# Expert matrices loaded as contiguous halves instead of every second 8 KB run

## What was changed

The rows of a gate, up or down matrix are dealt to the partitions in another order. Before, partition p held consecutive rows of the whole matrix, and a half took the first or second part of each partition's run: 8 KB taken, 8 KB left, over 2 MB. Now a half is the upper or lower half of the matrix, 1 MB in one run, and partition p holds consecutive rows of that half, again 8 KB. The two transposes read their source with the step that fits: 4 elements in place of 8 for the gathered tokens, 2 in place of 4 for the product. The path for experts with more than 128 tokens keeps the old order and so gets a transpose of its own.

```diff
--- before.py
+++ after.py
@@ -612,9 +612,9 @@
                 n, kind = UNITS_OF[i]
                 l, e, h = n // NE, n % NE, int(kind[1])
                 if kind[0] == "D":
-                    src = moe_w_down[l, e].rearrange("(p h k) d -> h p (k d)", p=P, h=2)
+                    src = moe_w_down[l, e].rearrange("(h p k) d -> h p (k d)", p=P, h=2)
                 else:
-                    src = (moe_w_gate if kind[0] == "G" else moe_w_up)[l, e].rearrange("(p h k) f -> h p (k f)", p=P, h=2)
+                    src = (moe_w_gate if kind[0] == "G" else moe_w_up)[l, e].rearrange("(h p k) f -> h p (k f)", p=P, h=2)
                 sp.dma_start(raw[i % SLOTS][:, :], src[h]).then_inc(unit_loaded[i % SLOTS], 16)
 
             def clear_rows():
@@ -1777,6 +1777,14 @@
                     last = nc.tensor.transpose(dst[:, k * P:(k + 1) * P], by_k[:, k, :], ident[:, :])
                 return last
 
+            def halves_to_columns(dst, src):
+
+                by_half = src[:, :].rearrange("p (h q k) -> p h k q", h=2, q=P)
+                for k in range(KD):
+                    last = nc.tensor.transpose(dst[:, k * P:(k + 1) * P], by_half[:, 2 * k // KD, k % (KD // 2), :],
+                                               ident[:, :])
+                return last
+
             pe.wait_ge(consts, 1)
             pe.wait_ge(vec_loaded, 16 * 3)
             pe.wait_ge(c_spread, 2)
@@ -1971,7 +1979,7 @@
                 pe.wait_ge(xg_loaded[n % 2], 16 * (n // 2 + 1))
                 if n:
                     pe.wait_ge(xT_ready, n)
-                strided_to_columns(PT, xg[n % 2]).then_inc(b_T, 1)
+                halves_to_columns(PT, xg[n % 2]).then_inc(b_T, 1)
 
             def gate_unit(n, kind):
 
@@ -2027,10 +2035,17 @@
                             last = mm(LATE_SUM[t][:, cols], spread_T[t][:, e, :], y_o[e][:, cols], start=e == 0, stop=e == 1)
                     last.then_inc(late_summed, 1)
 
-            def act_transpose(dst=PM):
+            def act_transpose():
+                by_half = act_r[:, :].rearrange("p (h s q) -> p h q s", h=2, s=P)
+                for q in range(KF):
+                    last = nc.tensor.transpose(PM[:, q * P:(q + 1) * P], by_half[:, 2 * q // KF, q % (KF // 2), :],
+                                               ident[:, :])
+                return last
+
+            def extra_act_transpose():
                 by_q = act_r[:, :].rearrange("p (s q) -> p q s", q=KF)
                 for q in range(KF):
-                    last = nc.tensor.transpose(dst[:, q * P:(q + 1) * P], by_q[:, q, :], ident[:, :])
+                    last = nc.tensor.transpose(BANK[0][:, q * P:(q + 1) * P], by_q[:, q, :], ident[:, :])
                 return last
 
             def down_block(n):
@@ -2092,7 +2107,7 @@
                                 last = mm(BANK[1], xT_x[:, q, :], up_x[:, q, :], start=q == 0, stop=q == KD - 1)
                             last.then_inc(m["pe"], 1)
                             pe.wait_ge(m["dve"], 3 * j + 3)
-                            act_transpose(BANK[0]).then_inc(m["pe"], 1)
+                            extra_act_transpose().then_inc(m["pe"], 1)
                             pe.wait_ge(m["act"], 3 * j + 3)
                             for half in range(2):
                                 for q in range(KF):
```

## What the kernel has to compute

```python
def rmsnorm(x, g):
    xf = x.astype(jnp.float32)
    y = xf * lax.rsqrt(jnp.mean(xf * xf, axis=-1, keepdims=True) + EPS)
    return (y * g.astype(jnp.float32)).astype(x.dtype)
...
def routed_experts(hf, expert_id, gate, w_gate, w_up, w_down):
...
    def run_block(args):
        xblk, e = args
        a = xblk @ w_gate[e]
        b = xblk @ w_up[e]
        return (jax.nn.silu(a) * b) @ w_down[e]

    yb = lax.map(run_block, (xb, blk_expert)).reshape(n_rows, d)
    out = jax.ops.segment_sum(yb * buf_gate[:, None], buf_tok, num_segments=t_tok + 1)
    return out[:t_tok]

def hier_moe(h, w_gr, b_gr, w_er, b_er, w_gate, w_up, w_down):
...
    gate = g_w * jax.nn.softmax(top_v, axis=-1)
    expert_id = g_sel[:, None] * EXPERTS_PER_GROUP + top_i.astype(jnp.int32)
    y = routed_experts(hf, expert_id, gate, w_gate, w_up, w_down)
    return y.reshape(bsz, s, d)
...
    for l in range(DEPTH):
        mod = c_act @ w_ada[l] + b_ada[l]
        sh_m, sc_m, g_m, sh_f, sc_f, g_f = [m[:, None, :] for m in jnp.split(mod, 6, axis=-1)]
        h = rmsnorm(x, norm_mix_g[l]) * (1 + sc_m) + sh_m
...
        x = x + g_m * y
        h = rmsnorm(x, norm_ffn_g[l]) * (1 + sc_f) + sh_f
        y = hier_moe(h, w_group_router[l], b_group_router[l], w_expert_router[l],
                     b_expert_router[l], moe_w_gate[l], moe_w_up[l], moe_w_down[l])
        x = x + g_f * y
    return rmsnorm(x, final_norm_g)
```

## The kernel as it stood

| | us |
|---|---|
| time, median of 3 runs | 1718.58 |
| lowest and highest | 1716.01, 1718.76 |
| span of the profiled execution, first to last instruction | 1711.7 |
| TensorE matmuls busy | 1624.6 (95%) |
| VectorE busy | 1522.1 (89%) |
| ScalarE busy | 1037.9 (61%) |
| TensorE in the chain that ended last | 89% of the span |

### Its profile

How to read it: one execution, slowest core, us unless ns; L and a number is a source line. 1 busy time by engine, 2 the same in 40 slices (tenths; PEclk the granted TensorE clock), 3 DMA queues, 4 the chain that set the end, 5 groups by cost and what they waited for, 6 DMA issues and landing times.

```text
span 1711.7 us, 20220 instructions
## 1 busy us (share of the span) xinstructions
PE 1624.6 (95%) x7870; PEld 1350.8 (79%) x7870; DVE 1522.1 (89%) x1212; ACT 1037.9 (61%) x865; POOL 440.8 (26%) x225
## 2 busy tenths in 40 slices
PE   3999999998999999999999989899999999999992
PEld 3787777887788888888888869788888888888881
DVE  5898977467899999999999988899999999999997
ACT  7521113225777777777777634587777777777762
POOL 2122222223235332222322100014523232222310
PEclk9899999998999999999999999899999999999996
DMA  9799643306999999999999875399999999999986
GB/s 353 229 351 350 238 153 114 153 37 238 408 351 384 383 385 387 387 384 379 384 391 389 324 290 224 118 341 375 386 380 390 383 387 387 379 387 388 382 314 259
DMA packets 130906, 552.89 MB, mean 323 GB/s; under 512 B 28357, under 2 KB 47329, under 8 KB 81657
## 3 DMA queue, kind: packets, MB, share of 16 engines
q1 hardware_dynamic: 97514, 503.30, 77.2%
q0 software_dynamic: 18432, 33.60, 5.2%
q10 hardware_dynamic: 14864, 14.69, 2.5%
HBM read 534.69 MB, written 50.37 MB: 342 GB/s over the span
## 4 chain that ended last, share of the span: by engine, by line
PE 89%; DVE 6%; ACT 3%; DMA 2%; issue 1%; POOL 0%; SPq 0%; DVEq 0%; ACTq 0%
PE ps L1983 13%; PE ps L1986 13%; PE ps L1990 13%; PE ps L2000 7%; PE ps L2003 7%; PE ps L2007 6%; PE ps L1825 3%; PE ps L1826 3%; PE ps L1827 3%; PE ps L1777 3%; PE ps L2033 2%; PE ps L1955 2%; PE ps L1957 1%; PE ps L2133 1%; PE ps L1956 1%; PE ps L1858 1%
## 5 line engine op out<-in xcount | busy, mean ns | idle before, releaser
L1582 DVE TENSOR_TENSOR unit_low<-unit,unit_high 128x2048 fp32r<-128x2048 f32 x384 | 856.8, 2288 | 5.1 <-ACT unit_high L1060 5.1
L1060 ACT ACTIVATE unit_high<-unit 128x2048 fp32r<-128x2048 f32 x384 | 735.5, 1915 | 60.6 <-DMA unit<-in_moe_w_up_dram 21.5
L838 POOL DMA_INDIRECT expert_rows<-y_out,assignment x64 | 224.8, 3513 | 780.4 <-DVE y_out L1611 757.3
L1983 PE MATMUL ps<-unit_high,block_columns_high 128*128 128x512 f32 x1024 | 280.6, 396 | 4.5 <-ACT block_columns_high L982 4.5
L1990 PE MATMUL ps<-unit_high,block_columns_low 128*128 128x512 f32 x1024 | 274.4, 390 | 0.7 <-DVE block_columns_low L1587 0.7
L1986 PE MATMUL ps<-unit_low,block_columns_high 128*128 128x512 f32 x1024 | 274.5, 390 | 0.1
L1986 PEld LDWEIGHTS ps<-unit_low,block_columns_high 128*128 128x128 f32 x1024 | 192.2, 188 | 41.6 <-DVE unit_low L1582 0.5
L1990 PEld LDWEIGHTS ps<-unit_high,block_columns_low 128*128 128x128 f32 x1024 | 192.1, 188 | 41.4 <-DVE block_columns_low L1587 1.2
L1983 PEld LDWEIGHTS ps<-unit_high,block_columns_high 128*128 128x128 f32 x1024 | 188.1, 189 | 40.9 <-ACT block_columns_high L982 5.4
L2000 PE MATMUL ps<-unit_high,act_columns_high 128*128 128x512 f32 x512 | 143.3, 402 | 1.8 <-ACT act_columns_high L1079 1.8
L1079 ACT ACTIVATE act_columns_high<-ps 128x512 fp32r<-128x512 f32 x64 | 38.3, 599 | 172.3 <-PE ps L2033 172.3
(11 more groups left out here) (247 smaller groups left out, 1959.9 us busy)
## 6 DMA issues: line engine op xcount, KB each, us to landing
unit<-in_moe_w_gate_dram SPq DMA_DIRECT2D x128, 1024.0 KB, 7.8
unit<-in_moe_w_up_dram SPq DMA_DIRECT2D x128, 1024.0 KB, 7.4
unit<-in_moe_w_down_dram SPq DMA_DIRECT2D x128, 1024.0 KB, 8.4
cond_w<-in_w_ada_dram SPq DMA_DIRECT2D x80, 512.0 KB, 5.9
y_in<-expert_rows SPq DMA_DIRECT2D x16, 1024.0 KB, 7.1
x_rows<-in_x_dram SPq DMA_DIRECT2D x8, 1024.0 KB, 9.8
cond_w<-in_w_ada_dram SPq DMA_DIRECT2D x8, 1024.0 KB, 11.0
in_w<-in_w_in_even_dram ACTq DMA_DIRECT2D x12, 512.0 KB, 9.5
```

The costliest lines, as they stand in the source:

```text
L838: g.indirect_dma_start(out=y_dram[l], out_offset=bass.IndirectOffsetOnAxis(ap=index, axis=0), in_=src[:, :], in_offset=None, bounds_check= ...
L1060: a.activation(high[k][:, :], raw[i % SLOTS][:, :], ACT.Copy).then_inc(unit_high, 1)
L1582: v.tensor_tensor(low[i % SLOTS][:, :], raw[i % SLOTS][:, :], high[k][:, :].bitcast(F32), ALU.subtract)\
L1983: mm(dst, xT_hi[:, q, :], high[k][:, cols], start=q == 0, stop=False)
```

## Expected

TensorE, busy 80.00 us of 80 us, was taken to pace the routed-expert stages. Gathered rows 0 to -2 us, product -1 to +1 us and starts 0 to -4.5 us summed to about -1 us: 1717.5 us, range 1709 to 1726.

## Measured

New time over old: 1.0033, so close to no change.

The kernel became slower: 1723.55 us (1722.20 to 1724.95) against 1718.01 us (1715.95 to 1719.67), medians of six runs each. That is 5.5 us, a ratio of 1.0033 with a 95% interval of 1.0022 to 1.0045.

What follows compares the result with a forecast made beforehand.

Steps and rivals of the forecast that it cites:

- the reason given for the slow side: Dense loads in routed-expert stages moving only 373 instead of 387 GB/s: 38 us more, about 1756 us; slower had chance 0.21.
- TensorE sets the pace: In the routed-expert stages TensorE is busy 80.00 us of 80 us at full granted clock and paces them.
- The step of a transpose is worth nothing: Gathered-row and product transposes: 99 ns each at step 8, 95 ns at step 4, so the step seems worth nothing.
- The term of the sum for the gathered rows: 512 gathered-row transposes going from step 8 to 4: 0 to -2 us, from 4 ns each if the step's.
- The product's transposes, from step 4 to 2: 256 product transposes at step 2, with no row: the same 4 ns either way, -1 to +1 us.
- Dense loads change little: Routed-expert loads keep their bytes and transfers; one landing sooner brings no earlier next one, as TensorE frees its slot.
- A gain at the starts of up to 4.5 us: First blocks of a layer: quicker landings could cut TensorE's 4.5 us wait on a conversion, five pieces; 0 to -4.5 us.
- The 21.5 us that the prediction took for ScalarE's wait for units: ScalarE's 21.5 us waiting for units, which quicker landings could give back, lies behind TensorE except in a layer's first blocks.

## Looking back

### Why the prediction was wrong

The forecast was 1717.5 us with no change as the likeliest; the kernel went to 1723.55 us, 0.33% slower. The time lay inside the range of 1709 to 1726 us, but the direction was wrong, and so was the reason given for the slow side.

- **Main cause.** The transposes of the gathered rows became slower when their step went from 8 elements to 4. TensorE paces the expert blocks and never idles in the steady ones, and each block has eight of these transposes. Their starts moved from 109 to 121 ns apart (medians; the first distance of a group stays at 108 ns), so that from the first to the last of the eight are 0.833 us where there were 0.765 us, and from the last to the next matmul 0.040 where there were 0.030 us. That is 0.078 us per block, 5.0 us over 64 blocks; the whole kernel lost 5.5 us. Putting the old step of 8 back, with the new loads kept, gave 1718.54 us, a ratio of 1.0005 (0.9996 to 1.0014) to the kernel before. Putting the step of 4 into the old kernel, with its old loads, gave 1722.77 us, a ratio of 1.0035 (1.0023 to 1.0047).
- **The rest of the block.** A steady block grew by 0.107 us in all. The two kernels that change one part each add up to it: 0.093 us with step 4 and the old loads, 0.013 us with the new loads and the old step. Over 64 blocks 0.107 us is 6.8 us, inside the interval of the measured ratio (3.8 to 7.7 us). Of the 0.093 us, 0.078 us are the transposes themselves; the rest lies next to them, as the twelve matmuls right behind them take 0.017 us longer together and the one ahead of them 0.002 us less. The 0.013 us lies in the same way around the product's transposes, mainly in the matmuls right behind them; whether their step of 2 or the new loads bring it is not shown. Over 64 blocks it would be 0.9 us, which the times do not tell from nothing.
- **TensorE sets the pace: right.** It was busy 80.00 us of 80 before and after, and a steady block grew from 17.753 to 17.860 us. With step 4 alone in the old kernel it was 17.847 us, with the new loads and the old step 17.767 us. This is also why so small a cost shows: nothing hides a longer stretch of TensorE.
- **The step of a transpose is worth nothing: the step that failed.** The prediction divided the time from the first transpose to the next matmul by the number of transposes: 0.79 us by 8 at step 8 (99 ns) and 0.38 us by 4 at step 4 (95 ns). But such a stretch is not n equal parts. It has n - 1 distances and one short exit of 30 to 40 ns, after which the next matmul starts. At step 8 that is 0.765 + 0.030 us; at step 4, in the product's transposes, it is 108 + 119 + 122 + 40 = 389 ns (medians of the kernel before). Four transposes at step 8 would have taken some 3 x 109 + 30 = 357 ns, an estimate from the distances of the gathered rows, so step 4 was the slower one; shared out over four instead of eight, the one short exit hid it. The term of the sum for the gathered rows thus had the wrong sign, 0 to -2 us, where the distances make +5.0 us and the whole 0.093 us per block 6.0 us.
- **The row that would have told it.** The kernel before already had step 4 in its product's transposes, with weight loads (LDWEIGHTS) of 204 ns on the mean against 188 ns for the gathered rows at step 8. The gathered rows at step 4 now take 208 ns. With nothing changed but the step of the gathered rows, from 1 to 8 in turn, the weight load took 140 to 238 ns and the distance between transposes rose with it as soon as the load was longer than 188 ns. Matmul rows alone showed little, since the two groups differ in count.
- **The product's transposes, from step 4 to 2: ±1 us, inside the bounds.** The bounds were a guess, as no row had step 2. The distance went from 119 to 118 ns; the kernel with only the loads and this step changed is at 1.0005 of the one before.
- **Dense loads change little: right, and no effect was found.** 8 KB packets took 338.3 ns on the mean after and 338.5 ns before, and the median landings stayed between 7.4 and 8.4 us. The way to the slow side that was named, a drop to 373 GB/s with 1756 us, did not happen: 385 GB/s are moved from 640 to 720 us where it was 387 GB/s, and blocks 0.6% longer ask for that much less. The new loads with the old step move 388 GB/s there, the old loads with step 4 move 386 GB/s: the new pattern is no slower, and the small fall goes with the longer blocks.
- **A gain at the starts of up to 4.5 us: it did not come, and its bound was too wide.** TensorE's wait was 4.6 us after and 4.5 us before. It is a wait for the rounded columns of the gathered tokens (`block_columns_high`) and not for a unit. In four of its five pieces before, ScalarE began that rounding within 0.1 us of the end of the transposes it needed, so an earlier unit had little to give there; the fifth piece was 1.4 us. The 21.5 us that the prediction took for ScalarE's wait for units was that for up units alone; for all units it was 40.1 us.

The two profiled executions are 9.6 us apart (1721.3 and 1711.7 us), more than the medians. Of that, 6.5 us lie between the starts of the first and the last block of the two layers (3.6 and 2.9 us), and 0.8 us ahead of the first block. Some 2.3 us lie between the layers, where 133.0 us became 135.4 us from the start of one layer's last block to the start of the next layer's first (before, from 969.3 to 1102.3 us; the first layer's expert matmuls last until 993 us). The kernel with the new loads and the old step, whose time is that of the kernel before within its interval, has 136.7 us there in its profile. So this part is not put down to the change.

What stays open is why a step of 8 elements (32 bytes) loads faster than every step from 2 to 7, and so why step 4 costs more than step 8. The Trainium skill, "Advanced Engine Details and Errata", section SBUF Cachelines, says that SBUF has lines of 16 bytes, that at least two hits on a line are needed to hide the latency of the access, and that an access to another line each time pays. By that rule step 2, two float32 elements to a line, would be free, and steps 4 and 8, one element to a line, would both pay. The rows agree in that step 1 is the fastest (140 ns) and step 4 slower (212 ns), and disagree in that step 2 takes 205 ns and step 8 only 188 ns; here the measurement decides, and the rule does not explain these rows.

### What to carry to other kernels

When a layout in memory is changed, ask which engine reads with another stride for it, as TensorE did here; if that engine sets the pace, cost the stride before the transfer. Read the cost of a group of back-to-back instructions from the distance between their starts, or from the weight-load rows, and compare only groups of the same count, because the last instruction of a group overlaps with what follows (here the next matmul started 30 to 40 ns after it, not 109 to 121 ns). A more regular address pattern gained nothing here, where the 8 KB packets took 338 ns either way.

### What the runs showed of the hardware that was not expected

The load of 128 float32 columns as weights does not grow steadily with the step between them: 140, 205, 199, 212, 200, 238, 216 and 188 ns at steps 1 to 8. A transpose started every 109 ns both at step 1 with loads of 140 ns and at step 8 with loads of 188 ns, so in this sweep loads up to 188 ns cost nothing; with 199 ns the distance was 116 ns and with 238 ns it was 134 ns. Reading 1 MB of a matrix in one run or in 8 KB runs with gaps of 8 KB made no difference to the 8 KB packets, 338.3 and 338.5 ns on the mean; with the new loads and the old step they took 337.2 ns, with the old loads and step 4 340.3 ns.
